# Attention of the previous head pair gathered in the odd slots of the dilated stage

### Which function is being tuned?

```python
xn = RMSNorm_pre(x)
[qa | ka | va | za | cq | ckv | kpe | zb | ma | mb] = xn @ W_in
# A_GROUPS = ((128, 1), (512, 4), (2048, 16)), 8 heads of 64 in each, blocks of 128 queries
s = einsum('nbqhd,nbkhd->nbhqk', qb, kk) * A_SCALE + bias     # bias: ALiBi by distance
s = where(valid, s, -inf)
p = exp(s - logsumexp(s))
o = einsum('nbhqk,nbkhd->nbqhd', p, vv)
# also returned: the last W_g rows of k and v of each head group, for the prompt
# (win*_prompt) and, shifted by 4 tokens, for the sample group (win*_sample)
```

### Which lines change?

The three parts of the attention move into one odd slot: `values(u-2)`, `turns(u-1)`, `scores(u)`, in this order, in slots 1 to 19, with even slots left to the projection. VectorE's and ScalarE's steps follow. The turning of values and keys moves from slots 18 to 21 to slots 20 to 23, the third sample projection from slot 22 to 17, and the fourth store of keys to slot 23. The waits for the PSUM buffer `B` are adapted to that order. Apart from that, GpSimd copies the windows of the two smaller head groups for two sequences with one DMA, both issued at the start of the v projection, in place of one each at the starts of v and k.

```diff
-COPIES = 4 * DB
+COPIES = 2 * DB + 2 * (DB // 2)
...
-        TURN_FROM = 18
+        TURN_FROM = 20
...
-            return slot // 2 if slot % 2 == 0 and slot < 2 * NU else None
+            return slot // 2 if slot % 2 == 1 and 0 < slot < 2 * NU else None
 
         def turned(slot):
-            return slot // 2 - 1 if slot % 2 == 0 and 2 <= slot <= 2 * NU else None
+            return slot // 2 - 1 if slot % 2 == 1 and 3 <= slot < 2 * NU + 2 else None
 
         def valued(slot):
-            return (slot - 3) // 2 if slot % 2 == 1 and 3 <= slot < 2 * NU + 3 else None
+            return slot // 2 - 2 if slot % 2 == 1 and 5 <= slot < 2 * NU + 4 else None
...
-                            if slot in (6, 14):
+                            if slot in (6, 14, 19):
                                 store_sample(n, slot // 8)
-                            if TURN_FROM < slot <= TURN_FROM + KN[n // 4]:
+                            if TURN_FROM < slot <= TURN_FROM + min(KN[n // 4], 3):
                                 store_keys(n, slot - TURN_FROM - 1)
                             if slot == SLOTS - 1:
+                                if KN[n // 4] == 4:
+                                    store_keys(n, 3)
                                 store_values(n)
-                                store_sample(n, 2)
...
-                    move(1, i * 2, 1, slice(0, kept[1]))
-                    move(0, i * 2, 1, slice(0, kept[0]))
-                    pool.wait_ge(k_ready, (i + DB) * 4 + 1)
-                    move(1, i * 2 + 1, 1, slice(0, kept[1]))
-                    move(0, i * 2 + 1, 1, slice(0, kept[0]))
+                    move(1, i * 2, 2, slice(0, kept[1]))
+                    move(0, i * 2, 2, slice(0, kept[0]))
...
-                        if slot in (4, 12, 22):
-                            lay_sample(n, (4, 12, 22).index(slot))
+                        if slot in (4, 12, 17):
+                            lay_sample(n, (4, 12, 17).index(slot))
...
                     for slot in range(SLOTS):
+                        if n and valued(slot) is not None:
+                            record(n - 1, valued(slot))
                         if n and turned(slot) is not None:
                             turn_out(n - 1, turned(slot))
                         if n and scored(slot) is not None:
                             mask(n - 1, scored(slot))
-                        if n and valued(slot) is not None:
-                            record(n - 1, valued(slot))
...
-                    if o == 2:
-                        pe.wait_ge(v_out, 4 * (n + 1))
-                    elif p:
+                    if o == 0:
+                        waits(pe, v_out, 4 * n)
+                    else:
                         pe.wait_ge(hs_out, p)
...
-                        pe.wait_ge(hs_out, n * 3 + 2)
+                        pe.wait_ge(hs_out, n * 3 + 3)
...
-                            if slot == 22:
+                            if slot == 17:
                                 sample(n, 2)
                         if n:
+                            if valued(slot) is not None:
+                                values(n - 1, valued(slot))
                             if turned(slot) is not None:
                                 turns(n - 1, turned(slot))
                             if scored(slot) is not None:
                                 scores(n - 1, scored(slot))
-                            if valued(slot) is not None:
-                                values(n - 1, valued(slot))
```

### What did one profiled run look like?

How to read it: one execution, slowest core, us unless ns; L and a number is a source line. 1 busy time by engine, 2 the same in 40 slices (tenths; PEclk the granted TensorE clock), 3 DMA queues, 4 the chain that set the end, 5 groups by cost and what they waited for, 6 DMA issues and landing times. The chain is left out here.

```text
span 3716.6 us, 51101 instructions
## 1 busy us (share of the span) xinstructions
PE 3355.4 (90%) x18808; PEld 2785.4 (75%) x18808; DVE 1319.8 (36%) x3549; ACT 957.3 (26%) x1862; POOL 419.5 (11%) x565
## 2 busy tenths in 40 slices
PE   3989999999999997999999987999999994259799
PEld 2868888888888886999999975666666663149787
DVE  5203222222232222222111115555656664853333
ACT  4412222222222222212222213333333331010121
POOL 0000000000000000000000003332232230013200
PEclk6989999999999997999999998999999997579899
DMA  3143333233223332322223213333222334656343
GB/s 117 27 155 121 119 123 120 95 107 120 84 86 109 110 104 71 97 81 82 85 83 87 85 62 124 112 113 113 89 86 70 104 111 145 224 180 216 127 136 116
DMA packets 349642, 408.38 MB, mean 110 GB/s; under 512 B 112041, under 2 KB 305290, under 8 KB 347370
## 3 DMA queue, kind: packets, MB, share of 16 engines
q1 hardware_dynamic: 308186, 182.18, 17.5%
q0 software_dynamic: 41232, 223.21, 17.3%
HBM read 318.14 MB, written 175.19 MB: 133 GB/s over the span
## 5 line engine op out<-in xcount | busy, mean ns | idle before, releaser
L109 PE MATMUL dil_PJ<-all_xT_hi,dil_w_hi 128*128 128x512 f32 x1152 | 475.4, 413 | 17.6 <-DVE dil_w_lo L633 17.6
L111 PE MATMUL dil_PJ<-all_xT_hi,dil_w_lo 128*128 128x512 f32 x1152 | 454.9, 395 | 0.0
L110 PE MATMUL dil_PJ<-all_xT_lo,dil_w_hi 128*128 128x512 f32 x1152 | 454.7, 395 | 0.0
L109 PE MATMUL gate_ps<-all_xT_hi,gate_w_hi 128*128 128x416 f32 x960 | 346.4, 361 | 13.1 <-DVE gate_w_lo L1081 13.1
L111 PE MATMUL gate_ps<-all_xT_hi,gate_w_lo 128*128 128x416 f32 x960 | 338.2, 352 | 0.0
L110 PE MATMUL gate_ps<-all_xT_lo,gate_w_hi 128*128 128x416 f32 x960 | 337.4, 351 | 0.0
L2175 PE MATMUL mla_S<-mla_k,mla_q 96*128 96x512 f32 (+3 forms) x640 | 291.2, 573 | 12.9 <-ACT mla_p L1963 7.5
L109 PEld LDWEIGHTS dil_PJ<-all_xT_hi,dil_w_hi 128*128 128x128 f32 x1152 | 217.2, 189 | 96.1 <-issue 37.5
L2203 PE MATMUL mla_O<-mla_v,mla_pT 128*128 128x66 f32 x2176 | 273.1, 275 | 4.6 <-DVE mla_rec L2122 4.6
L2203 PEld LDWEIGHTS mla_O<-mla_v,mla_pT 128*128 128x128 f32 x2176 | 265.1, 196 | 9.0 <-issue 7.2
L111 PEld LDWEIGHTS dil_PJ<-all_xT_hi,dil_w_lo 128*128 128x128 f32 x1152 | 216.7, 188 | 49.9
(11 more groups left out here) (268 smaller groups left out, 5487.1 us busy)
## 6 DMA issues: line engine op xcount, KB each, us to landing
out_win_sample<-in_state_win POOLq DMA_DIRECT2D x16, 4088.0 KB, 14.8
mla_kv<-in_state_win POOLq DMA_DIRECT2D x72, 512.0 KB, 12.6
scr_gates<-gate_out POOLq DMA_DIRECT2D x120, 208.0 KB, 2.3
mla_qb<-scr_hs POOLq DMA_DIRECT2D x32, 768.0 KB, 11.9
dil_raw<-in_w_in SPq DMA_DIRECT2D x36, 512.0 KB, 4.3
proj_gm<-scr_gates SPq DMA_DIRECT2D x40, 416.0 KB, 3.3
gate_ckv<-in_cache_ckv SPq DMA_DIRECT2D x256, 64.0 KB, 1.8
out_win_sample<-in_state_win POOLq DMA_DIRECT2D x8, 2032.0 KB, 8.1
```

Of the source, the lines that this page charges most:

```text
L109: pe.matmul(out, w[0], x[0], start=first, stop=False)
L110: pe.matmul(out, w[0], x[1], start=False, stop=False)
L111: return pe.matmul(out, w[1], x[0], start=False, stop=last)
```

### What were the times without the change?

| what | value |
|---|---|
| time, median of 3 runs | 3718.19 us (3709.33 to 3722.04) |
| time of the profiled execution | 3718.19 us |
| its span | 3716.6 us |
| PE busy | 3355.4 us (90%) |
| VectorE busy | 1319.8 us (36%) |
| ScalarE busy | 957.3 us (26%) |
| GpSimd busy | 419.5 us (11%) |
| granted clock, mean | 0.939 |

### Faster or slower?

Slower: a run takes 4.8% more time than it did.

The changed kernel takes 3892.92 us (median, 3885.83 to 3896.21), the kernel before 3715.1 us beside it. The ratio is 1.0476, with a 95% interval of 1.0449 to 1.0501: slower by 4.8%, where no change was forecast.

What follows compares the result with a forecast made beforehand. The prediction took PE, busy 200.00 of 200 us where the change acts, as the bound. It summed 3718 - 2 (switches) + 3 (last store of keys) = 3719 us, and predicted 3718 us, range 3708 to 3727.

Steps and rivals of the forecast that it cites:

- The merged window copies touch no wait of PE: Window copies for two sequences per DMA: claimed to delay no wait of PE, with no term in the sum.
- PE's switches: Returns to the projection in 11 pairs: 77 vanish, 0.1 us each, mostly offset by lost cover; about -2 us in all.
- the cover that a weight load gets from a long projection matmul: Block of eight value products: first weight load hides behind a projection matmul, 0.09 us; transposes behind short products lose it.
- all 8 us would be saved: Opposite case at the 77 vanished switches: cover kept, all 8 us saved, 3712 us; faster had 0.18.
- transposes behind value products would cost 0.1 us more than their rate: Strongest way to slower, in attention blocks: 77 x 0.1 + 3 makes 3729 us; slower by over 0.3% had 0.14.
- The last store of keys: Last round of slots: first unit's mask waits for this store (issue 2 us, landing 2.5), some 3 us late: +3 us.
- the forecast of no change: Whole kernel: 3718 us predicted, with 0.68 for no change, 0.18 for faster and 0.14 for slower by over 0.3%.

### Why was the prediction wrong?

The prediction said 3718 us, within 3708 to 3727, and the kernel took 3892.92 us.

**The main cause: the merged window copies, which ran on two DMA engines out of 16.** Each copy for two sequences was described with the two sequences as its outermost dimension. The trace shows two long packets of the larger copy in flight at a time, of 65,024 bytes and 2.4 us each, in place of 16 before; both copies were done after 80.3 us in place of some 9. On those two engines one short packet of the record stores or of the weight load got its turn for each long one: the slowest record store landed after 66.5 us in place of 10.0, the slowest weight load after 72.5 us in place of 4.4, and the issuing of six stores took 59.78 us. The masks wait for these stores, because there are four record buffers, and PE waits for the masks: 37.29, 45.48, 44.29 and 44.87 us, once in each of the last four pairs. That is 171.9 us in all; the span of the profiled execution grew by 170.6 us, as the rest of the change saved a little. The kernel before with the merged copies alone took 3906.02 us; the change with the copies put back took 3710.55 us against 3711.6 us.

The record buffers are not the whole path. At the first stall the weight load landed at 1103.60 us, 0.6 us ahead of the store that released the mask, and ScalarE's conversion of these weights stands ahead of its next unit's exponent in the program. So more record buffers alone would probably have left a large part of the stall; this was not tried.

**That it was the shape, and not the volume,** is shown by two kernels. With the same 5 MB issued at the same moment as four copies of one sequence each, the time was 3712.63 us. With one DMA for two sequences but 32 pieces outermost, sixteen long packets were in flight and it was 3719.08 us in one run; single runs of the kernel before lay between 3702.20 and 3719.33 us. A third kernel shows that few engines are not enough to do the harm: with 508 rows outermost and pieces of 4,096 bytes the copies took 45.1 us, but the stalls stayed away, at 3713.2 us against 3706.91 us. How much of the harm is due to two engines and how much to the long pieces is open. The Trainium skill states the rule for the number of engines, in "DMA: Bandwidth & Descriptors", section "Why a DMA increments its semaphore by 16 and not by 1": it is the largest number up to 16 that divides the outermost dimension larger than 1 of both sides. The traces agree three times: 2 gave two packets in flight, 32 gave sixteen, and 508 rows outermost gave four, the largest divisor of 508 below 16.

**The step that failed** was one sentence: "The merged window copies touch no wait of PE." It gave no reason and put the copies at nothing in the sum. PE indeed waits for none of these copies itself, but that was not enough: work that nobody waits for still occupies the DMA engines that others wait for, and the prediction did not ask how one DMA is spread over engines. The missing term was about 172 us: PE's waits for probabilities were 181.3 us in the changed kernel and 9.3 us with the copies put back.

**PE's switches: right in kind, and small.** The prediction set the 0.1 us saved at each of 77 vanished switches (returns from an attention block to the projection) against the cover that a weight load gets from a long projection matmul, and gave about -2 us in all; it was about -3. Without the merged copies, a pair took 103.30 us in place of 103.59, 0.04 us for each of the seven switches, and the last round of slots began 3.32 us earlier. The idea that all 8 us would be saved (its time should have read 3713 us, not 3712: 3718 - 8 + 3), and the idea that transposes behind value products would cost 0.1 us more than their rate, both fell.

**The last store of keys: the right wait, with one term misread.** The prediction had the first mask of the last round start some 3 us late. The mask waited 2.73 us for that store, and PE's wait grew from 2.56 to 4.80 us, 2.2 us. It took back two thirds of the 3.32 us. The landing was as put in, 2.4 us for 2.5, but the issue took 0.37 us and not 2 us: it was read as half of the 4.03 us in a row of two stores, and these hold the time between them too (in the kernel before they are issued at 1406.33 and 1409.99 us, 0.4 us each). That the sum came so near is in part luck. The reordering of the slots thus came out as the forecast of no change had it, and all of the miss lies in the other half of the diff.

### What carries over to other kernels?

Before two copies are merged into one, look at the outermost dimension of the new description: a small one (here 2) left the DMA to two engines, and the stores and loads that shared them paid. Put more pieces outermost (here 32 brought sixteen engines), or leave the copies single. A copy on which nothing waits is not free: ask which DMAs the critical engines do wait for (here the record stores, behind a ring of four buffers, and the weight loads), and what else is on their engines. And judge each part of a diff alone: here the large part was neutral, and merging a few copies cost 4.8%.

### What did the runs show of the hardware?

- A copy of 4064 KB between two tensors in HBM moved as 64 packets of 65,024 bytes, each 2.40 us long with two in flight and 2.98 us with sixteen; so it took about 77 us on two engines (64 x 2.40 / 2) and 13 us on sixteen (1023.47 to 1036.45 us).
- While such a copy ran on two engines, packets of another queue passed it one for one: from 1076 to 1100 us, 20 of 512 bytes and 20 of 65,024 bytes.
- SyncE's issuing of DMAs was held up meanwhile: six record stores took 59.78 us to issue, of which three took 10.29, 19.31 and 28.74 us; two of them otherwise take 0.81 us.
- A slow copy is not a harmful one by itself: with packets of 4,096 bytes, 0.16 us each, on four engines for each copy, both needed 45.1 us, and the time was 3713.2 us, close to the 3712.63 us of four copies that landed within 16.1 us each.
- The same block of 16 value products took 1.70 us up to a projection matmul (611.34 to 613.04 us in the kernel before) and 1.73 us up to a transpose (616.01 to 617.74 us in the changed kernel): going straight to transposes cost 0.03 us here.
